# Head scale ahead of the pooling context, gate logits one token tile per key product, another order of key units, column sums one block on

## The diff under test

Five edits, on all engines but GpSimd:

- `ORDER_K`: the units of column block 2 for tokens 0 and 1 stand directly behind the transposes "t5", and those of tiles 2, 6 and others move accordingly.
- `gates`: for the own tokens each of the first seven tiles is followed by a `yield`, so one tile's 16 matmuls stand behind each key product; ScalarE's and VectorE's generators skip seven steps in place of one.
- Output projection: `norm1(c - 1)` stands behind the second half of block 0, and no longer between its halves.
- Gate/up: `norm1(2)` and `norm2(1)` stand at unit 2 in place of unit 1, and with them `rsqrt`, `mean_eps` and the residuals of chunk 2, each one unit on.
- SyncE: for the second pair the scale is loaded first, and the wait for the last projection and the two context loads come behind it.

```diff
-ORDER_K = ("t0 00 t1 10 t2 01 t3 11 20 21 t4 30 31 40 41 t5 50 51 02 12 t6 22 32 42 52 t7 60 61 62 70 gg 71 gg 72 gg "
+ORDER_K = ("t0 00 t1 10 t2 01 t3 11 20 21 t4 30 31 40 41 t5 02 12 50 51 22 32 t6 42 52 60 61 t7 62 70 gg 71 gg 72 gg "
...
@@ pe_program, gates
-            if i == 3:
+            if i == 3 or (s0 and i < 7):
                 yield
@@ act_program and dve_program, gates
-        yield
+        for _ in range(7 if s0 else 1):
+            yield
@@ pe_program, output projection
-                if j == 0 and c > 0 and q == 0:
-                    norm1(c - 1, 4)
             ins.then_inc(*up("out_pe", "y", m))
+            if c > 0 and q == 0:
+                norm1(c - 1, 4)
@@ pe_program, gate/up
-        if it == 1:
+        if it == 2:
             pe.wait_ge(*at("out_act", "y", 23))
             norm1(2, 6)
             norm2(1, 7)
-        if it == 2:
             pe.wait_ge(*at("out_dve", "rs1", 1))
             pe.wait_ge(*at("out_dve", "rs2", 0))
@@ act_program and dve_program, gate/up
-        if it == 1:
+        if it == 2:
             rsqrt(L.rs1[:, 0:CH[2][1]], "rs1", 2)
...
-        if 1 <= it < 8:
-            residual(2, it - 1)
-            if it >= 3:
-                add2(2, it - 2)
-            if it == 7:
+        if 2 <= it < 9:
+            residual(2, it - 2)
+            if it >= 4:
+                add2(2, it - 3)
+            if it == 8:
                 residual(2, 7)
@@ sp_program
     def prompt(pair, side):
         sp.wait_ge(*at("proj_pe", pair, PROJ_LAST[7]))
         sp.dma_start(out=flat(L.gh), in_=L.g_head[:, pair * 1024:(pair + 1) * 1024].partition_broadcast(128).rearrange(
             "p a b -> p (a b)")).then_inc(*landed("gh", pair))
+        if pair == 1:
+            sp.wait_ge(*at("proj_pe", 1, PROJ_LAST[11]))
+            ext_load(3)
+            ext_load(2)
...
-    sp.wait_ge(*at("proj_pe", 1, PROJ_LAST[11]))
-    ext_load(3)
-    ext_load(2)
     prompt(1, side)
```

More of the change, by code:

```diff
@@ L2382, in samples, with ext_load @@
             yield
+    def ext_load(g):
+        sp.dma_start(out=L.ext[g].rearrange("p a b c -> p (a b c)"), in_=L.spoolT[g]).then_inc(*landed("ext%d" % g))
     def prompt(pair, side):
@@ L2402, in sp_program @@
     side.rest()
-    def ext_load(g):
-        sp.dma_start(out=L.ext[g].rearrange("p a b c -> p (a b c)"), in_=L.spoolT[g]).then_inc(*landed("ext%d" % g))
     side = Pace(samples(1), 1.0)
-    sp.wait_ge(*at("proj_pe", 1, PROJ_LAST[11]))
-    ext_load(3)
-    ext_load(2)
     prompt(1, side)
```

## The computation

```python
h = _rmsnorm(x, g_pre_mix)
u_pool, q, k, v, o_pre, i_pre, f_pre, gate_pre = jnp.split(h @ w_in, split_idx, axis=-1)
a, new_buf = _pool_mix(u_pool, pool_buf, start_pos, w_pool_grp, s_pool)   # window means of 2, 4, 8, 16 tokens
ig, lf = i_pre + b_i, jax.nn.log_sigmoid(f_pre + b_f)                     # gate logits: 8 columns of w_in
hm, C, n, m = _mlstm(q, k, v, ig, lf, C0, n0, m0)                         # 4 heads, chunkwise
hm = _rmsnorm(hm, g_head)                                                 # per-head scale g_head
bm = jax.nn.sigmoid(o_pre) * hm
merged = g_a * (a @ w_pa) + g_b * (bm @ w_pb)                             # g_a, g_b = sigmoid(gate_pre)
x = x + _rmsnorm(merged @ w_out, g_post_mix)                              # first column sums
h2 = _rmsnorm(x, g_pre_ffn)                                               # second column sums
f = (jax.nn.silu(h2 @ w_gate) * (h2 @ w_up)) @ w_down
x = x + _rmsnorm(f, g_post_ffn)
x = x + jax.nn.sigmoid(x @ w_ple_gate) * (p @ w_ple)
```

## Where the time went without the edit

| | before |
|---|---|
| time, median of 3 runs | 2415.58 us (2412.9 to 2703.53) |
| profiled execution: time | 2415.01 us |
| profiled execution: span of its slowest core, core 2 | 2413.4 us |
| spans of the 8 cores | 2405.9 to 2413.4 us |
| TensorE matmul busy | 2345.1 us, 97% |
| VectorE busy | 832.1 us, 34% |
| ScalarE busy | 514.0 us, 21% |
| GpSimd busy | 349.6 us, 14% |
| mean granted clock of TensorE, core 2 | 0.992 of full speed |

### One profiled run, no edit

One profiled execution on the slowest core, in us unless ns is written; L12 is line 12 of the kernel. 1 busy time (PEld: TensorE's weight loads), 2 busy tenths in 40 slices (PEclk: granted clock), 3 DMA queues, 4 the chain that ended last, 5 costly groups with the idle time before them and its releaser, 6 DMA issues.

```text
span 2413.4 us, 41121 instructions; the slowest of 8 cores (2405.9 to 2413.4 us)
## 1 busy us (share of the span) xinstructions
PE 2345.1 (97%) x15962; PEld 1390.2 (58%) x16063; DVE 832.1 (34%) x1582; ACT 514.0 (21%) x914; POOL 349.6 (14%) x541
## 2 busy tenths in 40 slices
PE   5999999998989999999999999999999999999999
PEld 4755545544554444444666666666666666666665
DVE  3552026314562111111266544444444400000742
ACT  5321015203522111111364211111011111111421
POOL 2010115313561000000000000000000001111243
PEclk9999999999999999999999999999999999999999
DMA  9350823984673345454368667777788644334763
GB/s 242 98 85 11 131 42 43 142 119 66 89 128 75 62 82 105 81 92 84 75 162 216 135 171 188 195 190 193 191 193 207 155 104 88 80 81 106 187 145 87
DMA packets 104895, 297.25 MB, mean 123 GB/s; under 512 B 10754, under 2 KB 44162, under 8 KB 91330
## 3 DMA queue, kind: packets, MB, share of 16 engines
q0 software_dynamic: 41296, 172.05, 41.7%
q1 hardware_dynamic: 57202, 111.40, 14.6%
q10 hardware_dynamic: 6208, 11.18, 1.2%
HBM read 400.98 MB, written 56.85 MB: 190 GB/s over the span
## 4 chain that ended last, share of the span: by engine, by line
PE 92%; DMA 3%; DVE 2%; issue 1%; ACT 1%; POOL 0%; DVEq 0%; ACTq 0%; SPq 0%; POOLq 0%
PE ps L985 27%; PE ps L1018 13%; PE ps L715 5%; PE ps L901 5%; PE ps L896 5%; PE ps L908 5%; PE ps L1041 4%; PE ps L769 4%; PE ps L946 4%; PE ps L586 3%; PE ps L913 2%; PE ps L696 2%; PE ps L559 2%; PE ps L470 2%; PE ps L870 2%
## 5 line engine op out<-in xcount | busy, mean ns | idle before, releaser
L985 PE MATMUL ps<-big 128*128 128x368 bf16 (+1 forms) x4224 | 654.9, 317 | 0.0
L985 PEld LDWEIGHTS ps<-big 128*128 128x128 bf16 x4224 | 410.6, 98 | 239.7 <-issue 7.7
L1018 PE MATMUL ps<-big 128*128 128x368 bf16 (+1 forms) x2112 | 324.9, 317 | 0.0
L1018 PEld LDWEIGHTS ps<-big 128*128 128x128 bf16 x2112 | 206.6, 98 | 118.2 <-issue 0.4
L1376 ACT ACTIVATE big<-big 128x352 f32<-128x352 f32 (+1 forms) x132 | 66.6, 504 | 541.4 <-DVE big L1972 541.4
L1974 DVE TENSOR_TENSOR big<-ps,big 128x352 f32<-128x352 f32 (+1 forms) x132 | 70.6, 535 | 197.9 <-PE ps L985 197.9
L1845 DVE TENSOR_TENSOR big<-big,ps 128x512 f32<-128x512 f32 (+1 forms) x48 | 25.5, 532 | 303.9 <-PE ps L908 303.5
L1041 PE MATMUL ps<-big 128*128 128x368 bf16 (+1 forms) x768 | 127.5, 320 | 0.0
L901 PE MATMUL ps<-big 128*128 128x512 bf16 (+1 forms) x768 | 125.8, 317 | 0.0
L715 PE MATMUL ps<-big 128*128 128x512 bf16 (+1 forms) x563 | 124.9, 379 | 0.8 <-issue 0.2
L908 PE MATMUL ps<-big 128*128 128x512 bf16 (+1 forms) x751 | 124.8, 316 | 0.9
(11 more groups left out here) (297 smaller groups left out, 2592.1 us busy)
## 6 DMA issues: line engine op xcount, KB each, us to landing
big<-wgu_t POOLq DMA_DIRECT2D x44, 1024.0 KB, 10.2
big<-sC SPq DMA_DIRECT2D x64, 512.0 KB, 6.6
CS<-big SPq DMA_DIRECT2D x64, 512.0 KB, 6.9
big<-wmg_t POOLq DMA_DIRECT2D x16, 1792.0 KB, 14.1
big<-wdn_t POOLq DMA_DIRECT2D x16, 1408.0 KB, 11.8
big<-sC POOLq DMA_DIRECT2D x64, 256.0 KB, 6.6
big<-wpg_t POOLq DMA_DIRECT2D x16, 576.0 KB, 11.2
big<-x POOLq DMA_DIRECT2D x8, 1024.0 KB, 21.5
```

Source lines behind the costliest of these rows:

```text
L985: ins = pe.matmul(bank(bb + half, n), w[:, 16 * half + kc, :], L.h2T[:, kc, t0:t0 + n], start=kc == 0, stop=kc == 15)
L1018: ins = pe.matmul(bank(it % 6, n), L.wdt[b % 4][:, kc, :], L.actc[c][:, kc, :], start=kc == 0, stop=kc == 43)
```

## Forecast, written ahead of the run

TensorE was taken as the bound, 92% of the chain that ended last. On core 6, 1.75 + 0.8 + 8.5 + 2.0 + 0.6 = 13.7 us led to 2399.1 us; with 1.6 and 0.6 us, 2401 us, range 2396 to 2408 us.

## Timing with the edit

The kernel now needs 0.56% less time.

| | before | after |
|---|---|---|
| median of 5 runs each | 2417.87 us | 2401.47 us |
| all runs | 2412.9 to 2703.53 us | 2400.89 to 2403.5 us |
| profiled execution, time | 2415.01 us | 2402.1 us |
| its slowest core and span | core 2, 2413.4 us | core 4, 2400.5 us |

The ratio is 0.9944, 95% interval 0.9926 to 0.9961. The forecast was 2401 us, 14.3 us less than before; measured are 14.1 us less. TensorE is still the bound: 93% of the chain that ended last, where the earlier trace rows had 92%.

A forecast was written before the change was run, and what follows sets the result against it.

The forecast's parts named there:

- A: Key-unit order: the 2.76 us wait behind the sixth transposes goes, 1.0 us comes behind the eighth; 1.75 us gained.
- B: Gate logits, one tile per key product: a shorter half-clock stretch at the first product; 0.8 us gained.
- D: Gate/up: unit 1 runs ahead of the last sums and covers the wait for the fold; 2.6 us at most.
- The fall I took for certain: Gate logits: the clock still falls to half near 164 us, for some 3.4 us.
- Rival 2: Gate logits: the half clock lasts as long as before; 2402.6 us, chance 0.13.
- rival 4: Key products: small gate matmuls hold the clock at half through all eight; 2419 us, chance 0.03.
- F: Second pair's head scale ahead of the context loads: 5.5 us wait and 2.4 us half clock go; 7.9 us.
- rival 1: Second pair: a wait for the normaliser state takes the scale's place, stalling up to 3 us; 2407 us, chance 0.10.
- C: Output projection: column sums one block on cover waits of 1.86 and 0.25 us, some 0.1 us new; 2.0 us gained.
- the term for core 6: Gate/up: the gain from unit 1 ahead of the last sums, only 0.62 us on core 6.
- Rival 3: Gate/up: the vector chain gives back the gain of the later last sums; 2402.5 us, chance 0.10.

The follow-up runs named there:

- b2: The changed kernel with the old order of key units; ratio 0.9953 to the kernel before.
- b1: The changed kernel with the gate logits of all eight token tiles again ahead of the first key product; ratio 0.9949 to the kernel before.
- a3: The changed kernel with the second pair's head scale issued behind the two context loads again; ratio 0.9963 to the kernel before, median 2409.3 us.
- a1: The kernel before, run once more unchanged; ratio 0.9997 to the kernel before.
- a2: The changed kernel, run once more unchanged; ratio 0.9938 to the kernel before, median 2403.8 us.
- a4: The changed kernel with the column sums of output projection and gate/up back where they were; ratio 0.9957 to the kernel before, median 2408.2 us.
- b4: The changed kernel with the sample tokens' gate chain spread over two more key products; ratio 0.9920 to the kernel before, profiled execution 2396.14 us.
- b3: The changed kernel with the last two context loads held back until TensorE has done sample unit 28; ratio 0.9930 to the kernel before.

## Afterwards

### Why the prediction was right, and where it was not

- **The time.** 2401 us forecast, 2401.47 us measured. The sizes of A, B and D were too small and two losses were missed, and they cancel: on the slowest core 13.7 us were added up, and the mean of the cores has 16.3 us won and 3.0 us given back. That the time came out to half a microsecond is luck. The chances added up to 1.00 and left none for an unnamed loss, which is what came.
- **A, 1.75 us:** mis-sized. The waits were exact, 2.76 us gone and 1.0 us new. But I took the clock behind the old stall to hold, as core 2 shows it in the earlier trace rows with 7.15 us. On five of the eight cores of that same profile it fell: A gave 2.1 us in the mean by b2, with two such cores, and 2.7 us by the first two profiles.
- **B, 0.8 us:** 1.3 us by b1, inside the bounds of -0.9 to 2.4. The fall I took for certain was absent on three cores of the first profile. The trace of before had shown both lengths: "the one length of 6.8 us here" was read on core 2, but on cores 5 and 7 the fall was 3.4 us and the first product took 4.07 and 4.17 us. The Trainium skill, page "TensorE: Matmul & The Clock Gate", section "What's actually happening", says of the first matmuls of a kernel that the count of slow ones differs from run to run. The trace agrees at this place (none, some 3.4 and some 6.8 us in one kernel), but the mean over cores moved with the order all the same. Rival 2 was true of one core in eight; rival 4, the swing through all eight products, on none.
- **F, 7.9 us:** 8.1 us by a3 and 8.6 us by the first profiles, in the mean. The scale was issued at 535.89 us, no wait and no fall followed it, and rival 1 did not come. Of the 8.1 us, 5.5 us reached the end in a3.
- **C, 2.0 us, and D, 2.6 us at most, 0.6 on the slowest core:** C gave 2.2 us with its 0.2 us wait. The rest of the 3.4 us between a1 and a2 is D, 1.2 us. Core 2, on which I read 2.6 us, was the late one; the term for core 6 (0.62 us) was the wait alone, which all cores of a1 have, and D gave twice that. A part of the rest is that the four small matmuls now run in one piece: from their start to the next product it is 2.17 us in a1 and 1.24 us in a2, on core 0. Rival 3 fell.
- **What failed** is the sentence "what is won earlier should reach the end in full: the weight and state loads there are released by TensorE's own progress and move with it". They are so released, but they are in flight together with the context loads, which hang on the same point of TensorE. I also wrote that I would be wrong if a stall of over 2 us stood behind 550 us that was not there before: the state wait reached 5.1 us, but it had been 3.1 us. Both waits stood in the view of the earlier trace rows, in lines that the prediction made no use of (its line 1037 is line 1036 of the changed kernel):

```profile
PE ps L639 <- DMA big<-sC: 3.1, 1, 3.1
...
PE ps L1037 <- DMA big<-wpg_t: 2.0, 1, 2.0
```

- **The 1.3 us given back at the state loads** I can't put down to the change. With a late scale the mean wait is 2.2, 1.8 and 2.3 us (before, a1, a3), with an early one 3.6, 3.6, 2.4, 1.8, 3.1 and 1.9 us (after, a2, a4, b1, b2, b4). The two sets overlap. That the context loads beside them make the state loads late is shown; why two executions had more of it stays open.
- **The 1.7 us behind line 1036.** The wait for the last stage's weights (wpg_t) makes 0.7 us of them, from 1.1 to 1.85 us in the mean; other waits make 0.4 us, and a lower granted clock some 0.5 us. Between a1 and a2 the wait grew by 2.1 us and the stretch by 1.9 us. Of eleven profiles (all but b3) I took each core's distance from its neighbour (0 and 1, 2 and 3, and so on) at line 1036, and its wait for wpg_t. Within 2 us of each other the wait is 3.2 us in the mean (34 cores), from 2 to 3.5 us 2.3 us (16), farther apart 1.15 us (38). In the first profile of before the four pairs are 4.1 to 5.3 us apart, in that of after 0.5, 1.8, 1.6 and 4.9 us. In each group the later core of a pair waits longer (4.3 against 2.1 us within 2 us). That fits a loss that grows when the scatter of the late scale no longer keeps neighbours apart. No run set that distance on purpose, so it is a reading and not a proof.

### What to carry to other kernels

Read the stall of every core, not of the slowest alone: the clock falls behind the same stall on one core and holds on the next, so here a stall cost its length plus a share of a fall. When a stall is removed, list the loads that start near the new point on every queue: here two transfers with one trigger collided, and issuing last the one that was needed last took the wait away. A change that makes all cores punctual may be charged for it where they all load at once; in this case that is a correlation at the last stage's weights, and at the state loads two runs (a4, b1) spoke against it.

### What I had not expected of the hardware

- A stall of 2.76 us let the clock fall on some cores and not on others of one execution, in the same program and at the same place; the 64 matmuls behind it took 8.81 or 7.15 us.
- On core 4 the slowest landing of a 256 KB load goes from 8.3 us to 13.2 us when each core has two 320 KB loads in flight beside it.
- The wait for the last stage's weights goes with the distance to the neighbouring core, 3.2 us within 2 us of it and 1.15 us beyond 3.5 us. This is a correlation over 88 cores' records, not an effect shown.
